# Prefix tiles of a hybrid encoder block: one transpose and one projection move ahead of their neighbours in TensorE's order

### What is the reference?

```python
def reference(x, ...):                                  # x: (4, 4096, 1024) float32
    h = rmsnorm(x, mix_pre_norm)
    u = h @ w_in                                        # z | x,B,C | dt | lru gate | lru x | merge gates
    u_z, u_xbc, u_dt, u_ly, u_lx, u_g = jnp.split(u, IN_SPLITS, axis=-1)
    y_a = ssd_mixer(u_z, u_xbc, u_dt, ...)              # conv4 + SiLU, chunked scan with a state
    y_b = rglru_mixer(u_ly, u_lx, ...)                  # conv4, r and i gates, linear recurrence
    g = sigmoid(u_g + gate_b)
    x = x + rmsnorm((g[0] * (y_a @ w_proj_ssm) + g[1] * (y_b @ w_proj_lru)) @ w_out, ...)
    h = rmsnorm(x, ffn_pre_norm)
    ...                                                 # GeGLU feed-forward with a conv3
    return x

def rglru_mixer(u_y, u_x, ...):
    xc = causal_dwconv(u_x, conv_w, conv_b)
    r = sigmoid(xc @ wr + br); i = sigmoid(xc @ wi + bi)    # in 16 blocks of 64
    log_a = -8 * r * softplus(-lam)
    a = exp(log_a); bx = sqrt(1 - exp(2 * log_a)) * i * xc
    h_t = a_t * h_(t-1) + bx_t                              # along the sequence
    return h * gelu(u_y)
```

### Which lines change?

In the three prefix tiles and in the last tile of the prefix, the transposes of chunk 1 go ahead of the third pair of `lx` columns. In the three prefix tiles, the second pair of `lx` columns of the next tile (`lx_ahead(ti, 3)`) goes ahead of the fifth pair of `xb` columns. No other engine's list changes.

```diff
@@ prefix_tile of pe_program
             B_T(ti, 7)
+            norm_T(1, nx, 1, 6)
             lx_ahead(ti, 0)
-            norm_T(1, nx, 1, 6)
             ri(ti, 2)
             norm_T(1, nx, 2, 7)
...
             decays(nx, 2)
+            lx_ahead(ti, 3)
             xb_kept(nx, 4)
             ri(nx, 0)
-            lx_ahead(ti, 3)
             xb_kept(nx, 5)
             ri(nx, 1)
             norm_T(1, nx + 1, 0, 6)
```

### Where does the old version spend its time?

One profiled execution on the slowest core, in us unless ns is written; L12 is line 12 of the kernel. 1 busy time (PEld: TensorE's weight loads), 2 busy tenths in 40 slices (PEclk: granted clock), 3 DMA queues, 4 the chain that ended last, 5 costly groups with the idle time before them and its releaser, 6 DMA issues.

```text
span 1727.9 us, 26900 instructions; the slowest of 8 cores (1723.9 to 1727.9 us)
## 1 busy us (share of the span) xinstructions
PE 1457.5 (84%) x8830; PEld 757.3 (44%) x8830; DVE 1303.4 (75%) x2014; ACT 1114.1 (64%) x2097; POOL 122.8 (7%) x198
## 2 busy tenths in 40 slices
PE   3667666647988979998898999988989998898997
PEld 1333333323444567644445544444554444445443
DVE  2778787978697578658976893899569668975982
ACT  3788888885799165536973652699266437964651
POOL 5021212010001000000010000000100000000000
PEclk9878787878999999999999999999999999999999
DMA  9999999999322524551235244421524551234342
GB/s 210 140 229 126 124 125 124 150 149 155 77 99 98 171 98 160 182 195 50 99 111 207 101 187 176 171 99 74 186 107 171 195 191 39 110 135 161 147 147 97
DMA packets 80525, 240.72 MB, mean 139 GB/s; under 512 B 5506, under 2 KB 51970, under 8 KB 60292
## 3 DMA queue, kind: packets, MB, share of 16 engines
q1 hardware_dynamic: 32548, 200.17, 33.1%
q0 software_dynamic: 47840, 38.83, 21.3%
HBM read 264.19 MB, written 47.19 MB: 180 GB/s over the span
## 4 chain that ended last, share of the span: by engine, by line
PE 53%; ACT 16%; issue 15%; DVE 14%; DMA 2%; DVEq 0%; ACTq 0%; POOL 0%; POOLq 0%
PE ps_pair L362 18%; PE ps_pair L710 15%; PE ps_pair L853 8%; ACT s_gen L882 5%; DVE s_gen L1357 4%; PE ps_pair L707 3%; PE ps_pair L446 3%; DMA s_slot<-w_in 2%; ACT s_junk L882 2%; DVE s_gen L1354 2%; ACT L882 2%; DVE s_ssm_state L1354 2%; DVE s_ybuf L1354 2%; PE ps_pair L562 1%; DVE s_x_tok L1357 1%
## 5 line engine op out<-in xcount | busy, mean ns | idle before, releaser
L1357 DVE SCALAR_TENSOR_TENSOR s_gen<-ps_pair,s_cvec,s_gen 128x511 f32<-128x511 f32 (+3 forms) x684 | 462.0, 740 | 63.1 <-ACT s_edge L882 61.1
L362 PE MATMUL ps_pair<-s_hT,s_slot 128*128 128x512 bf16 (+1 forms) x1664 | 379.2, 385 | 23.1 <-ACT s_gen L882 8.9
L882 ACT ACTIVATE s_gen<-ps_pair,s_cvec 128x512 f32<-128x512 f32 x292 | 210.6, 773 | 135.5 <-PE ps_pair L710 71.7
L710 PE MATMUL ps_pair<-s_hT,s_slot 128*128 128x512 bf16 (+1 forms) x1296 | 258.7, 362 | 12.4 <-ACT s_hT L882 12.4
L362 PEld LDWEIGHTS ps_pair<-s_hT,s_slot 128*128 128x128 bf16 x1664 | 160.8, 100 | 227.6 <-issue 53.4
L710 PEld LDWEIGHTS ps_pair<-s_hT,s_slot 128*128 128x128 bf16 x1296 | 128.7, 100 | 139.9 <-issue 13.2
L853 PE MATMUL ps_pair<-s_slot,s_regA 128*128 128x512 bf16 x768 | 169.8, 379 | 6.2 <-DVE s_gen L1357 4.8
L882 ACT ACT_TABLE_LOAD x95 | 121.9, 1283 | 43.1 <-DVE s_gen L1357 11.6
L882 ACT ACTIVATE s_junk<-ps_pair 128x512 bf16<-128x512 f32 (+2 forms) x49 | 36.2, 739 | 168.9 <-PE ps_pair L562 89.5
L362 PE MATMUL ps_pair<-s_regB,s_slot 128*128 128x512 bf16 (+2 forms) x576 | 128.5, 375 | 10.9 <-DVE s_ybuf L1357 6.2
L882 ACT ACTIVATE s_gen<-s_gen,s_cst 128x512 f32<-128x512 f32 x192 | 136.2, 776 | 0.3
(11 more groups left out here) (206 smaller groups left out, 2052.2 us busy)
## 6 DMA issues: line engine op xcount, KB each, us to landing
s_slot<-wscr SPq DMA_DIRECT2D x150, 1024.0 KB, 6.3
s_x_tok<-x SPq DMA_DIRECT2D x36, 512.0 KB, 9.3
wscr<-w_up POOLq DMA_DIRECT2D x12, 1024.0 KB, 105.1
out<-s_x_tok SPq DMA_DIRECT2D x16, 512.0 KB, 3.0
wscr<-w_down POOLq DMA_DIRECT2D x6, 1024.0 KB, 124.4
s_gen<-x SPq DMA_DIRECT2D x12, 512.0 KB, 6.9
s_slot<-w_in POOLq DMA_DIRECT2D x4, 1024.0 KB, 39.9
wscr<-w_in POOLq DMA_DIRECT2D x4, 1024.0 KB, 65.3
```

What stands on the lines that cost most here:

```text
L362: mm = pe.do.matmul(out, w[:, kc, co:co + 128], act_T[:, kc, cs], start=(kc == 0), stop=(kc == 7))
L710: mm = pe.do.matmul(pair[pr][:, k, ts], w[:, kc, co:co + 128], hT[:, kc, ts], start=(kc == 0), stop=(kc == 7))
L882: return act.do.activation(out=out, in_=in_, func=func, **kw)
L1357: return dve.do.scalar_tensor_tensor(out=out, in0=a, scalar=s, in1=b, op0=op0, op1=op1)
```

### How fast was the old version?

| | |
|---|---|
| time, median of 3 runs | 1730.4 us (1730.26 to 1731.38) |
| profiled execution, its own time | 1729.46 us |
| span of its slowest core (all cores: 1723.9 to 1727.9) | 1727.9 us |
| TensorE / VectorE / ScalarE busy over the span | 84% / 75% / 64% |
| one prefix tile, 157.5 to 243.0 us: TensorE / VectorE / ScalarE busy | 58.14 / 71.10 / 72.69 us of 85.50 |
| granted TensorE clock in that stretch | 0.76 |
| DMA share in that stretch, and from 460 to 480 us | 1.08, and 0.01 |

### Did it help?

The edit saved 0.79% of the run time.

The kernel takes 1716.93 us beside 1730.4 us before (medians of three runs each), about 13.5 us less; the ratio is 0.9921, with a 95% interval of 0.9899 to 0.9944. One further execution of each kernel fell into a slower state of the chip (1804.17 us before, 1839.71 us after) and is left out; with it the medians are 1730.89 and 1717.32 us. The profiled execution took 1716.93 us, with a span of 1715.3 us on its slowest core, 12.6 us under the span before, on the same core.

What follows compares the result with a forecast made beforehand. The prediction held the prefix bound by hand-overs between three ordered lists, not by any engine's work. 1730.4 us less 14 for the transposes, nothing for the lx pair, plus a little for uneven tiles, gave 1717 us, range 1709 to 1725.

Steps and rivals of the forecast that it cites:

- The first move: Chunk 1's transposes ahead of the projection, four prefix tiles: removes ScalarE's wait before its copy, about 14 us in all.
- each prefix tile: Gain from moving the transposes in each of the three prefix tiles: 3.5 to 4.1 us.
- The last tile: Last tile of the prefix, where the gates stand in another order: some 2.5 us gained from moving the transposes.
- VectorE's normalisation of the third and fourth chunks: On VectorE in a prefix tile: leaves about room for the full 4.1 us to come off.
- the transposes' input and bank are ready: On TensorE: the transposes, 0.61 us, moved ahead would fall into its idle time, a stand of 8.39 us.
- The second move: Next tile's lx pair ahead of the fifth xb pair: counted at nothing; warm gives some 2 us a tile, cold costs 0.5.
- the gap moves from the fifth pair of columns to the sixth: TensorE, xb pairs: projection fills the 4.18 us gap, which reappears because the sixth waits for a convolution ending at 150.94.
- the price of a cold pair: Sixth xb pair in a prefix tile, if it runs at the lower clock: costs 0.5 us a tile.
- the third prefix tile: Not treated apart for the lx pair's move: some 2 us back a tile if warm, 0.5 us cost if cold.
- No transfer began to bind: Transfers in the whole kernel: none found that starts to bind because of the change; no size given.
- a little: Allowance for the unevenness of the tiles, added after taking 14 us from 1730.4 us; no separate figure given.

### Why the prediction held

**The cause.** The gain is a wait of ScalarE. Its ordered list has the copy of the second normalised chunk (chunk 1) ahead of the cast, four SiLU and the gates of the recurrence; before the change the transposes that feed that copy came behind a projection, so ScalarE stood 3.56, 4.09, 3.98 and 3.23 us in the four tiles of the prefix, 14.9 us in all, with the cast's input ready. After the change it does not stand there at all, and the kernel takes 1716.93 us instead of 1730.4. With the transposes moved alone the kernel took 0.9925 of its time before, as with both moves (0.9921). With TensorE's order left as it was and only ScalarE's copy put behind the cast and the SiLU, it also took 0.9925. So what mattered is that ScalarE does not stand at that copy, not what TensorE does in between.

The Trainium skill's page "PSUM — Partial Sum Buffer", section "Engine vs sequencer instructions", says that the queues of ScalarE and VectorE are strict first-in, first-out. The trace agrees: the cast of the kernel before waited until 174.20 us behind the copy, although the convolution that it reads had ended at 166.2, as these lines of VectorE and ScalarE show.

```profile
162.15 4.03 DVE L1357 SCALAR_TENSOR_TENSOR s_gen<-ps_pair,s_cvec,s_gen 128x509 f32<-128x509 f32 x6
...
174.20 1.14 ACT L882 ACTIVATE s_xcb<-s_gen 128x512 bf16<-128x512 f32 x2
```

**The first move: 14 us forecast, 15.1 us measured in its quarters.** A quarter here is the part of a tile between two small copies of ScalarE that stand at the same places of its list in both kernels, and holds its wait for chunk 1. The terms were 3.5 to 4.1 us for each prefix tile; they came out at 3.54, 4.09 and 3.97. The last tile was put at 2.5 us and gave 3.50, the term of this sum that was mis-sized: its different order of gates was expected to cost a part, but ScalarE's wait for the gates there stayed nearly as it was (1.31 us before, 1.15 after). The statement that VectorE's normalisation of the third and fourth chunks leaves just that room held, too: a wait of VectorE of 3.46 us for ScalarE's gates, right behind that normalisation, is down to nothing, and ScalarE now waits 0.51 us for the transposes of the third chunk, which wait for that normalisation.

**A step that was wrong without harm.** The prediction said that the transposes' input and bank are ready, so that they fall into TensorE's idle time. The bank was not: chunk 0 has the same one, and ScalarE copies it out only at 162.75 to 163.75. So the transposes ran at 164.00, and the projection started at 165.23 instead of right behind its convolution, which ended at 163.0. That was off the path, because ScalarE comes to the gates only at 171.37, and the matmuls of the gates, which stand behind the projection in TensorE's list, ran from 170.26. With both moves and another bank, which was free at once, nothing was gained: that kernel took 0.9944 of the time before.

**The second move: counted at nothing, measured at a small loss.** The forecast that the gap moves from the fifth pair of columns to the sixth was right: 4.18 us went to 0.72, and 4.03 us appeared. The sixth pair ran cold, 5.30 us for 16 matmuls that take 3.61 us at the upper clock, and ScalarE's wait behind it grew from 2.27 to 2.74 us, the 0.5 us that the prediction gave as the price of a cold pair. Alone, the move made the kernel slower by 2.4 us (ratio 1.0014, interval 1.0004 to 1.0025). The term that was missed is the third prefix tile, which the prediction took to be like the first two: there the old gaps were 1.98 and 0.57 us, both pairs ran at the upper clock, and the move made one gap of 2.73 us and a cold pair, for 1.7 us in that quarter on every core and 0.8 us in the next. In the combined kernel that quarter is 1.36 us longer on the slowest core, though the one before it is 1.1 us shorter there. Whether the change would be faster without the second move, the timings don't show: 0.9925 and 0.9921 lie in each other's intervals. One profiled execution of each points that way: counted from the same instruction of ScalarE in the first prefix tile to the first own tile, as means over eight cores, the first move alone took 361.8 us and both moves 362.8 (375.7 before).

**No transfer began to bind.** The DMA share stayed at 1.07 in the first quarter of the second prefix tile and 1.09 in the last one of the first (1.08 in both before), no wait of TensorE, VectorE or ScalarE in the prefix is put down to a transfer, and the gain of the prefix reached the end but for 0.8 us.

The predicted 1717 us thus rests on a mechanism that the runs bear out. That it was met within 1 us is partly luck: the first move gave 1.1 us more than was said in its four quarters, and 2.5 us were lost elsewhere on the slowest core, for which the prediction had only "a little"; the second move has a part in that loss, and the rest of it was not traced to a cause.

### What carries over to other kernels?

When an engine with an ordered list waits for something small, look at what the producer has put ahead of it in its own list, and whether the small thing needs that: here 0.61 us of transposes stood behind 8.39 us of waiting and 6.41 us of projection. The same wait can be taken out at either end, by moving the producer's small work up or the consumer's waiting step down, and trying both separates the cause from side effects. Filling a gap with ready work paid nothing here, because the next hand-over waited for the same engine, VectorE: the gap came back one step later, with matmuls at the lower clock behind it.

### What did the runs show of the hardware?

A gap that was gathered into one piece cost TensorE its clock where two shorter ones had not: behind 1.98 us and 0.57 us of idle time 16 matmuls of 512 columns took 3.61 us each time, behind one gap of 2.73 us they took 5.30 us. The granted clock was 1.00 during the pairs of 3.61 us, and 0.55 in the first 2.6 us of the pair of 5.30 us (0.81 in the rest). One matmul of 512 columns started 0.21 us after another at the upper level (172.87 and 173.08 us after the change) and 0.43 us at the lower (174.92 and 175.35 us in the kernel with the other bank).

The Trainium skill's page "TensorE: Matmul & The Clock Gate", section "Wait — 56ns, not 53.3ns?", gives 215.7 and 426.7 ns for this distance at 2.4 and 1.2 GHz, for back-to-back matmuls of 512 columns. The trace agrees with both figures (0.21 and 0.43 us).

Transposes that waited for their bank and so ran right ahead of the projection went with a granted clock of 0.77 in that quarter; run 6.5 us earlier in their quarter, with a gap of 5.05 us before the projection, with 0.70. What looked like a needless wait did not cost time, and taking it out brought none: that quarter became 0.4 us longer.
